# Second-layer experts of a two-layer diffusion backbone: 64 sorted rows, whole fp32 weight slabs, two column halves

## Chip, cores, metric

The kernel is written for one core of one Trainium2 chip. Times are device microseconds of a whole execution, the median of several runs; lower is better.

## What is computed

Two layers over 256 latent and 256 context rows of width 1024, everything in float32. A layer has token mixing (a gated linear recurrence, a pooling mixer, grouped-query attention and an output projection) and then a mixture of 16 experts, of which a router picks one group of four and two experts in it for each row. The experts are where the change lies:

```
for e in range(N_EXPERTS):                       # 16
    a = jax.nn.silu(h @ wg[e]) * (h @ wu[e])     # (N, 1024) @ (1024, 512), twice
    y = y + combine[:, e:e + 1] * (a @ wd[e])    # (N, 512) @ (512, 1024)
```

Layer 1 runs them on all 512 rows, the last layer on the 256 latent rows alone, as only these are an output. With two experts per row that makes 1024 and 512 (row, expert) pairs. The modulation (shift, scale, gate) of each layer comes from `silu(c) @ w_mod`, twelve slabs of 512 columns a layer.

## The kernel before

One program with a hand-written order on each of five engines, tied by counting semaphores. SyncE issues the weight loads from one queue, in order. `ring` holds two slabs of 2 MB (128 partitions x 16 KB) for `w_mod`, `w_in` and `w_out`; the first four `w_mod` slabs go to `early`, and the input rows (`x_sb`) are loaded between the second and third of them.

**Projection.** After the row norm, eight transposed chunks of the rows leave PSUM through modulation (L1082 on ScalarE, L1404 on VectorE), are rounded to fp32r (`h_hi`, `h_rounded`) and get a low part (`h_lo`, `h_rest`). `w_in` is split the same way (`in_rounded`, `in_rest`). Each product is three fp32r matmuls: high by high, high by low, low by high. The first group takes each chunk as its low part is ready; `group()` gives each group a PSUM bank.

**Sorted rows.** The router's results are turned into a slot for each (row, expert) pair; GpSimd scatters the rows to `X_s` in DRAM in order of expert (L561). `offs` holds each expert's first slot. Expert `e` takes the 128 slots from `offs[e]` on; results go to `Y_s` at the same slots, in order of expert, so that the next expert overwrites what the last one wrote past its own rows. If an expert has more than `LONG_FROM` = 128 rows, a serial loop behind `long_lists` does all experts again, tile by tile. At the end GpSimd gathers the two results of each row (L575), and they are weighted, multiplied by the gate and added.

**Experts.** Each has gate, up (1024 x 512) and down (512 x 1024), 2 MB each. SyncE loads them as six half slabs of 1 MB into the six buffers of `raw` (L419), each let go when the half slab six places before it has been used (`moe_used`). ScalarE rounds each half to `w_hi` (recorded at its helper, L1027) and VectorE takes the rest as `w_lo` (L1682). TensorE makes three matmuls of 128 rows by 512 columns for each product (`half_slab`, L956). The order is staggered: the next expert's gate stands around this one's transposes, and its up behind this one's down:

```
for e in range(NE):
    if e + 1 < NE:
        half_slab(e + 1, 0)
    act_transposed(e)
    if e + 1 < NE:
        half_slab(e + 1, 1)
    half_slab(e, 4)
    half_slab(e, 5)
```

Sorted rows come in as tiles of 128 (`tile_transposed`, `tile_kept`), the first three ahead of the first experts and the rest among them. `kept_busy(bank, n)` issues n matmuls whose results nothing uses. The four matmuls of `mod_slab` (L615) go to four 32-column groups of the array, those of L765 to two 64-column halves.

## Time and profile before

| | |
|---|---|
| median of 3 runs | 1370.77 us (1367.22 to 1377.81) |
| the profiled execution, its own time | 1368.54 us |
| its span, first to last instruction | 1366.9 us |
| mean granted TensorE clock, share of full | 0.937 |
| TensorE matmul busy | 1176.6 us (86%) |
| VectorE busy | 921.9 us (67%) |
| ScalarE busy | 705.8 us (52%) |
| GpSimd busy | 182.1 us (13%) |
| DRAM read, written | 300.28 MB, 26.25 MB |

Busy times are of one execution, taken by the hardware profiler. Matmuls overlap in the array, and a burst's busy time is less than the sum of its instructions' durations. A plain fp32 matmul appears as two matmul instructions. In the rows PE is TensorE, PEld its weight loads, DVE VectorE, ACT ScalarE, POOL GpSimd and SP SyncE.

### The profile page before, as it was taken

The page shows a single profiled execution, that of the slowest core. Times are in us where ns is not written, and L with a number is a line of the kernel's source. Part 1 is how long each engine was busy: PE and PEld are TensorE (multiplying, and loading weights), DVE is VectorE, ACT ScalarE, POOL GpSimd, SP SyncE. Part 2 cuts the span into 40 slices and gives each one's busy share as a digit, 9 for nine tenths or more (in the row PEclk, how much of TensorE's full clock was granted, in tenths as well). Part 3 has the DMA queues.
Part 4 walks back from the last instruction along what each step waited for, and adds up shares of the span by engine and source line. Part 5 has one row for each costly group of instructions (what it writes and reads, how often), then busy time and mean ns, then how long its engine had stood idle before and what let it go on. Part 6 is the DMA issues. An engine that isn't in the chain of part 4 may idle for free.

```text
span 1366.9 us, 16012 instructions
## 1 busy us (share of the span) xinstructions
PE 1176.6 (86%) x6086; PEld 895.0 (65%) x6086; DVE 921.9 (67%) x985; ACT 705.8 (52%) x776; POOL 182.1 (13%) x170
## 2 busy tenths in 40 slices
PE   6699979879987999999997597787985999999992
PEld 4488835564466788887777486544555788877771
DVE  1436286872264899999992736578445899998982
ACT  2433256620132888787772432355032878877760
POOL 0001160620002000000002010445002000000001
PEclk9799989999997999999998798899997999999996
DMA  9331335314255999999985031535634999999982
GB/s 378 126 124 62 129 133 185 124 62 185 76 233 190 356 416 403 376 395 386 384 339 201 30 124 62 200 124 185 249 121 151 350 383 394 393 382 382 371 315 108
DMA packets 47359, 327.60 MB, mean 240 GB/s; under 512 B 5280, under 2 KB 7584, under 8 KB 17328
## 3 DMA queue, kind: packets, MB, share of 16 engines
q1 hardware_dynamic: 39184, 297.15, 56.6%
q0 software_dynamic: 8096, 29.40, 5.5%
q8 instruction: 50, 0.82, 0.2%
q14 instruction: 29, 0.24, 0.0%
HBM read 300.28 MB, written 26.25 MB: 239 GB/s over the span
## 4 chain that ended last, share of the span: by engine, by line
PE 26%; DVE 17%; DMA 14%; issue 7%; ACT 5%; POOL 2%; DVEq 0%; ACTq 0%; POOLq 0%; PEldq 0%; SPq 0%
PE banks L956 17%; DMA arena<-in_moe_w_down 9%; DVE w_lo L1682 4%; DVE arena L1330 3%; PE banks L866 2%; DVE xs L1688 2%; PE banks L716 2%; DMA ring<-in_w_in 1%; ACT xs L1027 1%; DMA arena<-in_moe_w_up 1%; ACT w_hi L1027 1%; POOL expert_in L561 1%; PE banks L714 1%; DVE arena L1525 1%; ACT acs L1027 1%
## 5 line engine op out<-in xcount | busy, mean ns | idle before, releaser
L1682 DVE TENSOR_TENSOR w_lo<-arena,w_hi 128x2048 fp32r<-128x2048 f32 x192 | 431.7, 2284 | 31.4 <-ACT w_hi L1027 30.9
L1027 ACT ACTIVATE w_hi<-arena 128x2048 fp32r<-128x2048 f32 x192 | 367.7, 1918 | 136.6 <-DMA arena<-in_moe_w_down 43.5
L956 PE MATMUL banks<-w_hi,xs 128*128 128x512 f32 x1024 | 330.5, 393 | 0.6 <-DVE xs L1688 0.6
L956 PEld LDWEIGHTS banks<-w_hi,xs 128*128 128x128 f32 x1024 | 192.7, 188 | 39.8 <-DVE xs L1688 0.8
L956 PE MATMUL banks<-w_lo,xs 128*128 128x512 f32 x512 | 199.6, 390 | 0.0
L956 PE MATMUL banks<-w_hi,acs 128*128 128x512 f32 x512 | 174.4, 405 | 12.1 <-DVE w_lo L1682 6.9
L1027 ACT ACTIVATE arena<-banks 128x512 f32<-128x512 f32 (+3 forms) x108 | 60.2, 570 | 143.8 <-PE banks L716 32.4
L956 PEld LDWEIGHTS banks<-w_hi,acs 128*128 128x128 f32 x512 | 98.1, 192 | 47.6 <-DVE w_lo L1682 17.2
L956 PEld LDWEIGHTS banks<-w_lo,xs 128*128 128x128 f32 x512 | 96.3, 188 | 18.9
L956 PE MATMUL banks<-w_lo,acs 128*128 128x512 f32 x256 | 101.6, 397 | 0.0
L568 POOL DMA_DIRECT2D expert_out<-ring x32 | 17.2, 537 | 594.7 <-issue 594.7
L866 PE MATMUL banks<-ring,actT 128*128 128x512 f32 x192 | 85.9, 608 | 1.7 <-ACT actT L1027 1.1
L639 PE MATMUL banks<-first_c 128*128 128x128 f32 x512 | 74.2, 314 | 10.2 <-issue 5.1
L639 PEld LDWEIGHTS banks<-first_c 128*128 128x128 f32 x512 | 71.6, 228 | 16.5 <-issue 9.8
L716 PE MATMUL banks<-in_lo,h_hi 128*128 128x256 f32 (+1 forms) x224 | 69.7, 311 | 0.0
L866 PEld LDWEIGHTS banks<-ring,actT 128*128 128x128 f32 x192 | 37.1, 195 | 49.5 <-issue 47.8
L468 POOL TENSOR_TENSOR small<-small 128x4 f32<-128x4 f32 (+2 forms) x12 | 23.6, 1965 | 276.8 <-DVE small L1374 146.2
L1027 ACT ACTIVATE arena<-arena 64x512 f32<-64x512 f32 (+3 forms) x84 | 43.9, 533 | 30.3 <-DVE arena L1330 19.2
L1330 DVE TENSOR_TENSOR arena<-banks,mod 128x512 f32<-128x512 f32 x12 | 8.3, 692 | 73.4 <-PE banks L866 73.4
L1330 DVE TENSOR_TENSOR arena<-arena 128x512 f32<-128x512 f32 (+5 forms) x64 | 48.9, 764 | 11.9 <-ACT arena L1027 9.9
L956 PEld LDWEIGHTS banks<-w_lo,acs 128*128 128x128 f32 x256 | 49.3, 192 | 9.1
L806 PE MATMUL banks<-arena 128*128 128x256 f32 x168 | 41.6, 400 | 10.8 <-ACT arena L1027 10.8
...
## 6 DMA issues: line engine op xcount, KB each, us to landing
...
```

What stands on the lines that cost most here:

```text
L468: E.step(g.tensor_tensor(dst, src, mhalf[:, 0:src.shape[-1]] if len(src.shape) == 2 else mhalf[:, 0:src.shape[1] * src.shape[2]].rearrange ...
L561: g.indirect_dma_start(out=X_s, out_offset=bass.IndirectOffsetOnAxis(ap=idx[:, c, i:i + 1], axis=0), in_=rows[:, i, :], in_offset=None).th ...
L568: pool.dma_start(Y_s[bass.ds(at, P), :], y_e).then_inc(S["ystore"], 16)
L639: mm(ps[bank][:, 0:P], ident[:], ident[:], start=True, stop=True)
L716: last = mm(b[:, 0:tk[1] - tk[0]], a[u][:, j * P:(j + 1) * P], w[t][:, tk[0]:tk[1]], start=start, stop=stop)
L806: last = mm(level_bank(l, v, j)[:, c * 2 * P:(c + 1) * 2 * P].rearrange("p (a t) -> p a t", a=2), KP[v % 2][:, c, j * P:(j + 1) * P], QP[v ...
L866: last = mm(ps[g_ % 4][:], actT[:, k, i * P:(i + 1) * P], w[:, k, :], start=(k == 0), stop=(k == KD - 1))
L956: last = mm(bank, act2[:, a, ka, :], w[b][:, k, 512 * h:512 * h + 512], start=(ka == 0 and a + b == 0), stop=(ka == kk - 1 and a == 1))
L1027: return A(o, i, ACT.Copy)
L1330: E.step(v.tensor_tensor(o, a, b, op), name)
L1682: v.tensor_tensor(w_lo[:, i % 6], raw[:, i % 6, :], w_hi[:, i % 4].bitcast(f32), ALU.subtract).then_inc(S["w_rest"], 1)
L1688: v.tensor_tensor(xs[:, e % 2, 1], xT[:, :, bass.ds(at, P)], xs[:, e % 2, 0].bitcast(f32), ALU.subtract).then_inc(S["x_rest"], 1)
```

## The change

Layer 1's experts stay as they are. Layer 2's are written anew:

- Each expert takes 64 slots from `offs[e]` on, and `LONG_FROM` is 64 rows in this layer.
- Weights come as whole slabs of 2 MB into six buffers (`whole`), three in `arena`, one each over `actT`, `rows` and the first ring slab, loaded as these come free. They are used as they are, as plain fp32; the splits of this layer go.
- All four tiles of sorted rows are loaded and transposed ahead of the first expert (`rows_turned`, `rows_kept`), and VectorE copies the 64 rows of an expert together (`rows_taken`).
- Gate goes to partitions 0 to 63 and up to 64 to 127 of one bank, the matmuls in pairs; down's two column halves the same way.
- Order: gate and up, the product's transposes, down, and then the next expert.
- The result is 64 rows by 1024, stored with two DMAs; GpSimd waits for each expert's store ahead of the next.

Outside these: the input rows are loaded ahead of the first four `w_mod` slabs; ScalarE makes the squares ahead of the first copy of modulation parts; `w_in`'s first split and the evictions are in a new order; and the first two projection groups of each layer run together, the high parts of the rows first and the low parts at the end.

The diff, cut (removed lines of the old experts' code, which stays as it is for layer 1 with an indent, are left out):

```diff
+        SHORT = 64
+        xT_s = arena[:, 0:KD * (4 * P + SHORT)].rearrange("p (k n) -> p k n", k=KD)
+        xe_s = [arena[:, 4608 + D * t:4608 + D * t + D] for t in range(4)]
+        flat = ring[:].rearrange("p a b -> p (a b)")
+        xc = flat[:, SLAB:SLAB + 1024].rearrange("p (b k s) -> p b k s", b=2, k=KD)
+        acT = flat[:, SLAB + 1024:SLAB + 1536].rearrange("p (b k s) -> p b k s", b=2, k=KF)
+        sgl_s, act_s = flat[:, SLAB + 2048:SLAB + 2560], flat[:, SLAB + 2560:SLAB + 3072]
+        y_s = flat[:, SLAB + 3072:SLAB + 4096].rearrange("p (b n) -> p b n", b=2)
+        whole = ([arena[:, 9216 + SLAB * i:9216 + SLAB * i + SLAB] for i in range(3)]
+                 + [actT[:].rearrange("p a b -> p (a b)"), rows[:].rearrange("p a b -> p (a b)"), flat[:, 0:SLAB]])
+        SLABS = [(e_, m) for e_ in range(NE) for m in range(3)]
+        STORED = 16 * (NE + 1)
...
-        LONG_FROM = P
+        LONG_FROM = [P, SHORT]
...
-            return eng.If(n_max > LONG_FROM)
+            return eng.If(n_max > LONG_FROM[l])
...
+            sp.dma_start(x_sb[:], T["rows_in"].rearrange("p (i d) -> p i d", i=NT)).then_inc(S["x_in"], 16)
             for s in range(4):
-                if s == 2:
-                    sp.dma_start(x_sb[:], T["rows_in"].rearrange("p (i d) -> p i d", i=NT)).then_inc(S["x_in"], 16)
                 sp.dma_start(early[s], T["w_mod"][0, s].rearrange("p (k n) -> p k n", k=KD)).then_inc(es[s], 16)
...
+                else:
+                    def whole_loaded(i):
+
+                        e, m = SLABS[i]
+                        src = wts_e[m][e].rearrange("(p k) n -> p (k n)", k=KF if m == 2 else KD)
+                        sp.dma_start(whole[i % 6], src).then_inc(ml[i % 6], 16)
+
+                    sp.wait_ge(S["omix"], NT + tiles_of(1))
+                    for i in range(3):
+                        whole_loaded(i)
+                    slabs(RING_LOOP[1])
+                    sp.wait_ge(S["lpt"], NT + tiles_of(1))
+                    whole_loaded(3)
+                    sp.wait_ge(S["scat"], 16 * 2 * (NT + tiles_of(1)))
+                    for t in range(4):
+                        sp.dma_start(xe_s[t], X_s[t * P:(t + 1) * P, :]).then_inc(es[t], 16)
+                    whole_loaded(4)
+                    sp.wait_ge(S["slab_used"], RING_LOOP[1])
+                    for i in range(5, len(SLABS)):
+                        if i >= 6:
+                            e, m = SLABS[i - 6]
+                            sp.wait_ge(S["c_dn" if m == 2 else "c_gu"], e + 1)
+                        whole_loaded(i)
+                    sp.wait_ge(S["c_dn"], NE)
+                    sp.wait_ge(S["ystore"], STORED + 32 * NE)
                 with long_lists(sp, l):
...
+                    for e in range(NE):
+                        pool.wait_ge(S["y_a"], NE + e + 1)
+                        at = pool.value_load(offs[0:1, e:e + 1], min_val=0, max_val=4 * P)
+                        if e:
+                            pool.wait_ge(S["ystore"], STORED + 32 * e)
+                        for h in range(2):
+                            pool.dma_start(Y_s[bass.ds(at, SHORT), 512 * h:512 * h + 512],
+                                           y_s[64 * h:64 * h + 64, e % 2, :]).then_inc(S["ystore"], 16)
+                    pool.wait_ge(S["ystore"], STORED + 32 * NE)
...
+                    if q == 0:
+                        pair = [group(), group()]
+                        E.wait("xt_v", 4 * l + 1)
+                        for ki, k in enumerate(CHUNKS):
+                            h = k < 4
+                            if ki % 4 == 0:
+                                E.wait("in_rest", 10 * l + h + 1)
+                            E.next("h_round")
+                            for b, (c, j) in zip(pair, jobs):
+                                x = h_hi[:, k, j * P:(j + 1) * P]
+                                mm(b, x, in_hi(l, h)[:, k % 4, :], start=(ki == 0), stop=False)
+                                mm(b, x, in_half(l, h, in_lo)[:, k % 4, :], start=False, stop=False)
+                        for b, (c, j) in zip(pair, jobs):
+                            for ki, k in enumerate(CHUNKS):
+                                if b is pair[0]:
+                                    E.next("h_rest")
+                                last = mm(b, h_lo[:, k, j * P:(j + 1) * P], in_hi(l, k < 4)[:, k % 4, :], start=False, stop=(ki == KD - 1))
+                                if ki == 3 and (c, j) == jobs[-1]:
+                                    last.then_inc(S["in_used"], 1)
+                            last.then_inc(S["proj"], 1)
+                            gi += 1
+                        if len(jobs) == 2:
+                            pe.wait_ge(S["proj"], E.n["proj"])
...
+                    kept_busy(6, 12)
+
+                    def rows_turned(t):
+
+                        pe.wait_ge(es[t], 32)
+                        if t == 1:
+                            pe.wait_ge(S["mod_ev"], NMOD * L)
+                        if t >= 2:
+                            pe.wait_ge(S["x_tile"], sorted_tiles(0) + t - 1)
+                        for k in range(KD):
+                            last = tr(ps[4 + 2 * (t % 2) + k // 4][:, (k % 4) * P:(k % 4 + 1) * P], xe_s[t][:, k::KD], ident[:])
+                        last.then_inc(S["xtr"], 1)
+
+                    def landed(e, m):
+
+                        i = SLABS.index((e, m))
+                        pe.wait_ge(ml[i % 6], 16 * (NE + i // 6 + 1))
+                        return whole[i % 6].rearrange("p (k n) -> p k n", k=KF if m == 2 else KD)
+
+                    def gate_up(e):
+
+                        pe.wait_ge(S["x_rest"], NE + e + 1)
                         if e >= 2:
...
+                            pe.wait_ge(S["a_d"], NE + e - 1)
+                        w = [landed(e, m) for m in range(2)]
+                        for k in range(KD):
+                            for m in range(2):
+                                last = mm(ps[e % 2][64 * m:64 * m + 64, :], xc[:, e % 2, k, :], w[m][:, k, :], start=(k == 0), stop=(k == KD - 1))
+                        last.then_inc(S["c_gu"], 1)
+
+                    def act_turned(e):
+
+                        pe.wait_ge(S["a_d"], NE + e + 1)
+                        if e >= 2:
+                            pe.wait_ge(S["a_rest"], NE + e - 1)
+                        for k in range(KF):
+                            last = tr(ps[2 + e % 2][:, 64 * k:64 * k + 64], act_s[0:64, k::KF], ident[0:64, 0:64])
+                        last.then_inc(S["atr"], 1)
+
+                    def down(e):
+
+                        pe.wait_ge(S["a_rest"], NE + e + 1)
+                        if e >= 2:
+                            pe.wait_ge(S["y_a"], NE + e - 1)
+                        w = landed(e, 2)
+                        for k in range(KF):
+                            for h in range(2):
+                                last = mm(ps[4 + e % 2][64 * h:64 * h + 64, :], acT[:, e % 2, k, :], w[:, k, 512 * h:512 * h + 512],
+                                          start=(k == 0), stop=(k == KF - 1))
+                        last.then_inc(S["c_dn"], 1)
+                    for t in range(4):
+                        rows_turned(t)
+                    pe.wait_ge(S["x_tile"], sorted_tiles(0) + 4)
+                    for e in range(NE):
+                        gate_up(e)
+                        act_turned(e)
+                        down(e)
+                    pe.wait_ge(S["y_a"], 2 * NE)
...
-                if l == 0:
-                    mod_copy(0, 0)
...
                 if l == 0:
-                    for s in range(1, 4):
+                    for s in range(4):
                         mod_copy(0, s)
+                    in_rounded(0, 0)
                     E.wait("mod_ev", 4)
                 E.wait("xt", 2 * l + 1)
-                E.wait("xt", 2 * l + 2)
+
+                def h_evicted(k):
+
+                    for s in range(2):
+                        last = A(actT[:, k, SEQ * s:SEQ * s + SEQ].rearrange("p (i t) -> p i t", i=NT),
+                                 ps[k].rearrange("p (i s t) -> p i s t", i=NT, s=2)[:, :, s, :], ACT.Identity,
+                                 bias=modn[:, l, 0, k, s:s + 1], scale=modn[:, l, 1, k, s:s + 1])
+                    E.step(last, "xt_a")
...
+                h_evicted(4)
+                h_evicted(6)
+                E.wait("xt", 2 * l + 2)
+                h_rounded(4)
+                h_rounded(5)
+                h_evicted(2)
+                h_rounded(6)
+                h_rounded(7)
+                if l == 0:
+                    in_rounded(0, 1)
+                h_evicted(0)
+                for k in (2, 3, 0, 1):
+                    h_rounded(k)
...
+                    def rows_kept(t):
+
+                        act.wait_ge(S["xtr"], sorted_tiles(0) + t + 1)
+                        for h in range(2):
+                            last = copy(xT_s[:, 4 * h:4 * h + 4, t * P:(t + 1) * P], ps[4 + 2 * (t % 2) + h].rearrange("p (k s) -> p k s", k=4))
+                        E.step(last, "x_tile")
+
+                    def gate_silu(e):
+
+                        act.wait_ge(S["c_gu"], e + 1)
+                        if e:
+                            act.wait_ge(S["a_d"], NE + e)
+                        A(sgl_s[64:128, :], ps[e % 2][0:64, :], ACT.Silu).then_inc(S["silu"], 1)
+
+                    def y_kept(e):
+
+                        act.wait_ge(S["c_dn"], e + 1)
+                        if e >= 2:
+                            act.wait_ge(S["ystore"], STORED + 32 * (e - 1))
+                        copy(y_s[:, e % 2, :], ps[4 + e % 2]).then_inc(S["y_a"], 1)
+                    for m in ROUTER_MODS[l]:
+                        mod_copy(*m)
+                    for t in range(4):
+                        rows_kept(t)
+                    for e in range(NE):
+                        gate_silu(e)
+                        y_kept(e)
...
+                def h_evicted(k):
+
+                    for s in range(2):
+                        last = v.tensor_scalar(actT[:, k, SEQ * s:SEQ * s + SEQ].rearrange("p (i t) -> p i t", i=NT),
+                                               ps[k].rearrange("p (i s t) -> p i s t", i=NT, s=2)[:, :, s, :],
+                                               modn[:, l, 1, k, s:s + 1], modn[:, l, 0, k, s:s + 1], ALU.mult, ALU.add)
+                    last.then_inc(S["xt_v"], 1)
+                h_evicted(5)
+                h_evicted(7)
+                if l == 0:
+                    in_rest(0, 0)
+                h_rest(4)
+                h_rest(5)
+                h_evicted(3)
+                h_rest(6)
+                h_rest(7)
+                E.wait("xt", 2 * l + 2)
+                h_evicted(1)
+                if l == 0:
+                    in_rest(0, 1)
+                for k in (2, 3, 0, 1):
                     h_rest(k)
...
+                    def rows_taken(e):
+
+                        at = dve.value_load(offs[0:1, e:e + 1], min_val=0, max_val=4 * P)
+                        if e >= 2:
+                            dve.wait_ge(S["c_gu"], e - 1)
+                        v.tensor_copy(xc[:, e % 2], xT_s[:, :, bass.ds(at, SHORT)]).then_inc(S["x_rest"], 1)
+
+                    def gated(e):
+
+                        dve.wait_ge(S["silu"], NE + e + 1)
+                        if e:
+                            dve.wait_ge(S["atr"], NE + e)
+                        v.tensor_tensor(act_s[0:64, :], sgl_s[64:128, :], ps[e % 2][64:128, :], ALU.mult).then_inc(S["a_d"], 1)
+
+                    def act_kept(e):
+
+                        dve.wait_ge(S["atr"], NE + e + 1)
+                        if e >= 2:
+                            dve.wait_ge(S["c_dn"], e - 1)
+                        v.tensor_copy(acT[:, e % 2], ps[2 + e % 2][:, 0:KF * SHORT].rearrange("p (k s) -> p k s", k=KF)).then_inc(S["a_rest"], 1)
+                    for m in ROUTER_MODS[l]:
+                        mod_out(*m)
+                    dve.wait_ge(S["x_tile"], sorted_tiles(0) + 4)
+                    rows_taken(0)
+                    rows_taken(1)
+                    for e in range(NE):
+                        gated(e)
+                        act_kept(e)
+                        if e + 2 < NE:
+                            rows_taken(e + 2)
```

## Rows read from the trace of the kernel before

**Rows 1.** Windows: busy us (instructions) of each engine, clock, DMA share, GB/s

```profile
1100.00:1150.00 50.00, 49.90 (x224) 40.67 (x223) 47.63 (x30) 40.44 (x30) 1.06 (x2) 1.00 1.01 396
...
1250.00:1300.00 50.00, 48.56 (x214) 39.13 (x215) 44.81 (x27) 38.42 (x28) 1.59 (x3) 1.00 0.99 374
```

**Rows 2.** Groups of instructions, 1000 to 1366 us: busy, mean, idle

```profile
L1682 DVE TENSOR_TENSOR w_lo<-arena,w_hi 128x2048 fp32r<-128x2048 f32 x96 | 215.7, 2284 | 14.9 <-ACT w_hi L1027 14.8
...
L1027 ACT ACTIVATE w_hi<-arena 128x2048 fp32r<-128x2048 f32 x96 | 183.9, 1919 | 75.6 <-DMA arena<-in_moe_w_down 27.1 <-DMA expert_in<-rows,idx 19.3 <-DMA arena<-in_moe_w_up 17.1
```

**Rows 3.** SyncE's waits, 1000 to 1366 us: total us, times, longest

```profile
SPq L419 <- PE banks L956: 240.5, 90, 7.0
```

**Rows 4.** SyncE's DMA issues in order of time: start us, us, line, what

```profile
1041.35 0.33 SPq L422 DMA_DIRECT2D arena<-expert_in  x1
...
1225.44 3.56 SPq L419 DMA_DIRECT2D arena<-in_moe_w_gate  x2
...
1297.50 3.56 SPq L419 DMA_DIRECT2D arena<-in_moe_w_gate  x2
```

**Rows 5.** DMA totals, of 7 to 35 us and of 1240 to 1300 us

```profile
DMA packets 1219, 11.81 MB, mean 422 GB/s; under 512 B 111, under 2 KB 509, under 8 KB 525
...
DMA packets 3359, 22.45 MB, mean 374 GB/s; under 512 B 366, under 2 KB 366, under 8 KB 876
```

**Rows 6.** Timeline of TensorE, three bursts of plain fp32 matmuls

```profile
901.13 1.09 PE L765 MATMUL banks<-arena 128*64 128x128 f32 x16
...
974.43 14.00 PE L866 MATMUL banks<-ring,actT 128*128 128x512 f32 x32 [0.53 <-ACT actT L1027]
...
1003.11 1.92 PE L615 MATMUL banks<-ring,cmix 128*32 128x512 f32 x16 [0.40 <-PE banks L866]
```

**Rows 7.** Timeline, the last experts of layer 2

```profile
1320.43 0.58 ACT L1252 ACTIVATE ring<-banks 128x512 f32<-128x512 f32 x1
...
1330.71 0.68 DVE L1695 TENSOR_TENSOR ring<-ring,banks 128x512 f32<-128x512 f32 x1
...
1331.44 0.75 PE L964 MATMUL banks<-first_c,ring 128*128 128x128 f32 x4 [1.68 <-DVE ring L1695]
...
1340.95 0.69 DVE L1707 COPY ring<-banks 128x512 f32<-128x512 f32 x1 [7.40 <-PE banks L956]
```

**Rows 8.** Timeline of TensorE, the start of layer 2's experts

```profile
1044.53 1.97 PE L932 MATMUL banks<-first_c,arena 128*128 128x128 f32 x8 [10.11 <-DMA arena<-expert_in]
...
1050.83 0.49 PE L956 MATMUL banks<-w_hi,xs 128*128 128x512 f32 x1
```

**Rows 9.** Timeline, the start of layer 1

```profile
10.49 3.64 PE L615 MATMUL banks<-arena,cmix 128*32 128x512 f32 x16 [10.49 <-DMA arena<-in_w_mod]
...
20.25 1.06 ACT L1063 ACTIVATE arena<-x_sb 128x1024 f32<-128x1024 f32 x1 [5.40 <-DMA x_sb<-in_rows_in]
...
20.68 2.96 PE L615 MATMUL banks<-arena,cmix 128*32 128x512 f32 x16
...
24.97 0.60 ACT L1027 ACTIVATE parts<-banks 128x512 f32<-128x512 f32 x1
...
46.29 0.99 DVE L1404 TENSOR_SCALAR actT<-banks,modn 128x256 f32<-128x256 f32 x2
...
56.05 0.80 PE L716 MATMUL banks<-in_hi_a,h_hi 128*128 128x512 f32 x1 [8.01 <-DVE in_lo L1364]
...
70.53 0.39 PE L716 MATMUL banks<-in_hi_m,h_lo 128*128 128x512 f32 x1
```

**Rows 10.** Timeline of TensorE, layer 2, first two projection groups

```profile
777.44 0.76 PE L716 MATMUL banks<-in_hi_a,h_hi 128*128 128x512 f32 x1 [2.67 <-DVE h_lo L1398]
...
790.47 0.39 PE L716 MATMUL banks<-in_hi_m,h_lo 128*128 128x512 f32 x1
```

**Rows 11.** Windows of half a microsecond around the last down projection

```profile
1333.50:1334.00 0.50, 0.39 (x1) 0.40 (x2) 0.05 (x1) 0.00 (x0) 0.00 (x0) 0.54 0.00 0
...
1336.50:1337.00 0.50, 0.50 (x3) 0.40 (x2) 0.00 (x0) 0.00 (x0) 0.00 (x0) 0.54 0.00 0
```

455 lines of the change are left out of this document (218 added, 237 removed).

## The prediction

> **What bounds the kernel now.** I read five views, in this order.
>
> The windows come first. Between 1100 and 1300 us, in the second layer's experts, TensorE is busy 49.9 and 48.6 of 50 us at the full 2.4 GHz, VectorE 45 to 48, ScalarE 38 to 40, and the DMA engines have share 1.01 and 0.99 [rows 1]. Four resources stand near full there, so the busy shares alone don't say which of them binds.
>
> The groups of instructions say what fills them [rows 2]: each half slab of weights is split by ScalarE (96 x 1919 ns = 184 us) and VectorE (96 x 2284 ns = 219 us) into a high and a low part, and TensorE makes three fp32r matmuls of each product (L955), 72 per expert.
>
> The DMA queue's waits show SyncE waiting 240.5 us in 90 waits for matmuls at L956, that is for a buffer to come free [rows 3]. So the loads are let go by TensorE; but its issues of one expert's first slab are 18.0 us apart late in the stage ((1297.50 - 1225.44)/4, [rows 4]), and the DMA has no slack then. The DMA rows give its two speeds: 422 GB/s with nothing but loads running, 374 GB/s here, where each expert also stores 0.5 MB [rows 5]. One expert's weights are 3 x 2.097 = 6.29 MB, so 14.9 us at 422 GB/s. The reading: TensorE and the DMA both bind now, and the DMA floor, 15 to 18 us per expert, stays whatever is done to the engines. That limits what this change can bring.
>
> **The change part by part.**
>
> *TensorE per expert.* It goes from 72 fp32r matmuls to 16 (gate, up) and 8 (down) plain fp32 ones of 64 stationary columns, issued in pairs on the two column halves. A plain fp32 matmul over 512 columns is two instructions here, and 32 of them take 14.00 us, so 0.4375 us a pass and 0.875 us a matmul at full clock [rows 6]. Whether halves overlap: eight quarter-array fp32 matmuls (16 instructions) take 1.92 us, where one after the other they would take 7.0; and 16 instructions of L765, which pairs 64-column halves, take 1.09 us including the last one's run of 0.27, a pitch of 0.055 us [rows 6]. Both are the pattern of this change, so I take a pair at the price of one: 12 pairs x 0.875 = 10.5 us, 7.0 for gate and up and 3.5 for down. If the halves don't overlap it is 21.0.
>
> *The chain inside an expert.* Each expert is now finished before the next one's gate and up, so TensorE stands between gate/up and down: Silu 0.58, the product 0.68, four transposes 0.75 [rows 7], the copy of 128 x 256 at some 0.4 (estimate, half of the 128 x 512 copy's 0.69 in [rows 7] and a little), and four handovers of about 0.04: 2.6 us. Before, the next expert's first half slab lay there. Chain per expert: 7.0 + 2.6 + 3.5 + 0.1 = 13.2 us. This is below the DMA floor, so the gap costs nothing while the clock holds; if that cover is gone (a chain above the DMA's pace), each microsecond of it costs 16.
>
> *ScalarE and VectorE.* All 192 splits of this layer go; per expert ScalarE keeps Silu and one copy, VectorE the product and two copies, about 1.2 and 2 us. Neither is near the chain. In the ScalarE queue the copy of the result waits for down ahead of the next Silu; both depend on TensorE in that order, so nothing is held up. GpSimd now waits for the earlier expert's store before it issues the next; a store lands within one expert's time, and only the last one is on the path.
>
> *DMA pace.* Loads 14.9 us. The old 18.0 us less 14.9 leaves 3.1 us for a store of 0.52 MB: 1.24 for its bytes at 422 GB/s and 1.9 by which it slows the loads. The new store has half the bytes in as many rows. If the slowing goes away: 14.9 + 0.6 = 15.5. If it goes by the number of rows: 18.0. If it goes by bytes: 16.5. I take 16.6, as the bytes' price is the one the rows give a figure for; 15.5 and 18.0 are the bounds. Whole slabs instead of halves change no bytes; the queue then holds up to five transfers of 2 MB instead of about three of 1 MB, which can't slow it.
>
> *Start of the stage.* SyncE is let past the scatters at 1041.35 [rows 4]; I leave that time as it is. Six slabs (two experts) are there or under way by then instead of three. The first sorted tile is transposed 3.2 us later, 1044.53, 1.97 us at the low clock [rows 8]. Now four tiles are turned before any matmul: 4 x 2.0 = 8.0, last copies 1.1, gathering 64 rows 0.7: gate/up of expert 0 begins at 1054.4 (now the first matmul is at 1050.83). It starts at the low clock as `kept_busy` was dropped between the tiles: 7.0 + 1.7 = 8.7 us, so 1063.1. The six slabs and tiles (2.1 + 4.2 MB behind 1041.35) are in by about 1057, so the DMA idles until 1063.1, when the seventh slab may go. From there 42 slabs, 14 experts' worth, at 16.6 us, and 2 us to land: 1063.1 + 232.4 + 2 = 1297.5.
>
> *End of the stage.* The last up slab is in 5.0 us ahead of the last down slab; then 8.7 (a cold start) + 2.6 + 5.2 (down, partly cold): 1297.5 - 5.0 + 16.5 = 1309.0. Now the last copy starts at 1340.95 [rows 7]. What follows, 26.0 us to the end of the span (store, gather, combining, output), is unchanged but for a second store instruction. Gain: 31.9 us.
>
> *The first layer's start.* The input rows are loaded ahead of four 2 MB slabs. Now the first slab's matmuls start at 10.49 and the rows are there at 20.25, with the squares holding ScalarE until the copy at 24.97 [rows 9]. Now these trade places: rows at about 10, first slab 5.0 us later. The slab chain (matmul, copy, spread, `kept_busy`, second slab) shifts 5.0 and gets back 1.3 as the squares no longer stand before the second copy (23.64 to 24.97): the modulation is ready 3.7 us later. Behind it, the first split of `w_in` was made inside the row evictions, so the first projection matmul came 9.8 us after the first eviction (46.29 to 56.05) and the second group ended at 70.8 [rows 9]. Now ScalarE makes the split earlier, VectorE does its half right behind two evictions (2 x 1.0 + 2.3 = 4.3 us), and the two groups run together, high parts first: bound by VectorE (second split at 11.3, four low parts to 14.1, 16 matmuls), they end 18.7 us after the first eviction, against 24.5 now. Net -5.8 + 3.7 = -2.1. Bounds: -6 if the slab order costs nothing, +5 if the pairing gives nothing.
>
> *The second layer's projection* has the same pairing without the split; its two groups take 13.3 us from 777.44 [rows 10] for 48 x 0.2275 = 10.9 of matmul. Between 0 and -2.4; I take -1, since half of the slack is the cold clock.
>
> **Sum.** -31.9 - 2.1 - 1 = -35.0. The profiled execution took 1368.54 us (span 1366.9 and 1.6 around it), so 1333.5; the median of the runs is 2.2 above it: 1370.8 - 35.0 = 1336.
>
> **The rivals.**
>
> *The clock falls in the gap.* TensorE now stops for 2.6 us in each expert, with four short transposes in it, and again when it waits for the next slabs. Between the last gate/up of the present kernel and its down, 4 us with the same four transposes, the granted clock fell to half (0.54 over the half microsecond from 1333.50) and came back only at the end of that from 1336.50, after 3.3 us of matmuls [rows 11]. If it falls in every middle gap, down runs at 1.2 GHz (+3.5) and the head of the next gate/up too (+1.0): 13.2 + 4.5 = 17.7 us per expert, above the DMA's 16.6; 14 x 1.1 = 15, so 1351. Against it: the gap is shorter than the 4 us of the row. The Trainium skill, "TensorE: Matmul & The Clock Gate", section "HAM oscillation", says that a kernel whose burst for one weight tile is followed by a DMA wait loses the clock at every tile; [rows 11] agree that one gap suffices, and no row here shows a loop of them.
>
> *The halves run one after the other, or the clock stays low throughout.* Either makes a pair 1.75 us: 21.0 + 2.7 = 23.7 us per expert, TensorE bound. 16 x 23.7 from 1054.4 gives 1433.6, + 26.0 - 3 = 1457, and with 3.9 around the span 1460: slower. It decides from a pair of 1.27 us, where an expert takes 17.9 us ((1340.9 - 1054.4)/16). For it: no row has 64-column halves over 512 fp32 columns. Against: both rows of [rows 6].
>
> *The 64-row lists don't suffice.* The threshold for the long path falls from 128 to 64 rows. With the reference's inputs of seed 0 the fullest second-layer expert gets 62 rows, two short. If one had 65, the whole layer would be done again in the serial loop: 16 x (14.9 us of loads + 2 x 21 us of fp32 matmuls at least), over 900 us more. This is also the case in which the change doesn't do what it says.
>
> *The loads run at their undisturbed rate:* 15.5 per expert, -15: 1320.
>
> **How the numbers follow.** Forecast 0.70, clock 0.13, undisturbed loads 0.07, halves or low clock 0.05, long path 0.03, anything else 0.02. The range: from 1318 (15.5 per expert, and 2 more at the start) to 1358 (18.0 per expert, 14 x 1.4 = 20, and 2 at the start). It holds the first three cases. Within 1% (about what a measurement of this kernel can tell from no change) would be above 1357: the upper end of the forecast and of the clock case, 0.04. Slower 0.08, faster 0.88.
>
> **What would show each step.** Gate/up of one expert as 32 instructions in about 7 us and down in 3.5 at clock 1.00; a gap of 2.6 us between them; the DMA at share near 1 with TensorE idle some 3 us per expert; the first slab of an expert issued every 16.6 us; last down near 1306 with the start's 3 us taken off; VectorE and ScalarE under a third busy there; the first projection's two groups ending near 68.7. The prediction is wrong if pairs start 0.875 us apart by single passes, if the granted clock in the stage's windows is well under 1, or if the DMA has share under 0.9 while TensorE waits.

## The result and the profile after

The changed kernel takes 1308.51 us, the median of 4 runs (1302.54 to 1313.03). The kernel before, run beside it on the same chip, takes 1370.85 (4 runs). The ratio is 0.955, 95% interval 0.9514 to 0.9586: 62 us faster. The prediction said 1336, with a range from 1318 to 1358. The direction was right and the time lies below the range. The profiled execution shown below took 1302.54 us (span 1300.8), the fastest of its four, so totals read from it are some 6 us too kind; stages are better for comparing.

The windows of the second layer's experts, after (span, then busy us and instructions of TensorE, its weight loads, VectorE, ScalarE and GpSimd, clock, DMA share, GB/s):

```profile
1100.00:1150.00 50.00, 40.63 (x184) 14.35 (x182) 6.17 (x12) 4.15 (x7) 3.20 (x6) 0.97 1.01 427
1150.00:1200.00 50.00, 41.52 (x168) 14.49 (x164) 4.63 (x9) 3.56 (x6) 3.19 (x6) 0.90 1.01 427
1200.00:1250.00 50.00, 39.48 (x176) 14.71 (x176) 4.62 (x9) 4.15 (x7) 4.26 (x8) 0.97 1.01 427
```

Against [rows 1], TensorE, VectorE and ScalarE have all come down, and the rate of the DMA is flat at 427 GB/s where it was 396 and 374. The DMA share is 1.01 here, and it was 1.01 and 0.99 in [rows 1]: the engines were as busy by this column at 374 and 396 GB/s as they are at 427. That column was the trap of this case.

SyncE's issues of two experts, in order of time (start, us, engine and line, what):

```profile
1222.89 0.33 SPq L461 DMA_DIRECT2D arena<-in_moe_w_gate  x1
1223.26 0.43 SPq L461 DMA_DIRECT2D arena<-in_moe_w_up  x1
1230.74 0.33 SPq L461 DMA_DIRECT2D arena<-in_moe_w_down  x1
1238.21 0.33 SPq L461 DMA_DIRECT2D actT<-in_moe_w_gate  x1
```

The first slab of an expert is issued every 15.3 us (1238.21 - 1222.89), where [rows 4] had 18.0 and the forecast 16.6. Each expert moves 6.29 MB in and 0.26 MB out, 6.55 MB, which at 427 GB/s is 15.3 us. Nothing is left over for a slowing by the store.

One expert in the timeline:

```profile
1246.40 7.09 PE L1091 MATMUL banks<-arena,ring 128*64 128x512 f32 x32 [1.96 <-DMA arena<-in_moe_w_up]
1253.53 0.59 ACT L1453 ACTIVATE ring<-banks 64x512 f32<-64x512 f32 x1 [8.44 <-PE banks L1091]
1254.15 0.69 DVE L1922 TENSOR_TENSOR ring<-ring,banks 64x512 f32<-64x512 f32 x1 [12.67 <-ACT ring L1453]
1254.89 0.69 PE L1100 MATMUL banks<-first_c,ring 64*128 64x64 f32 x4 [1.40 <-DVE ring L1922]
1255.62 0.42 DVE L1929 COPY ring<-banks 128x256 f32<-128x256 f32 x1 [0.79 <-PE banks L1100]
1256.10 5.26 PE L1111 MATMUL banks<-arena,ring 128*64 128x512 f32 x16 [0.52 <-DVE ring L1929]
```

Gate and up take 7.09 us and the middle gap is 2.6 (1253.49 to 1256.10). Ahead of them TensorE had waited 1.96 us for the up slab (named in the first line): the loads bind. This down took 5.26 us; in 8 of the 16 experts it took 5.1 to 5.4 and in the other 8 it took 3.65, which is the clock falling in the gap. The chain is then 14.9 us instead of 13.3, still under the 15.3 of the loads, so it costs nothing here.

The two other stages that moved, after. First the start of layer 1:

```profile
47.05 1.90 DVE L1566 TENSOR_SCALAR actT<-banks,modn 128x256 f32<-128x256 f32 x4
...
48.87 2.28 DVE L1528 TENSOR_TENSOR in_lo<-ring,in_hi_a 128x2048 fp32r<-128x2048 f32 x1
...
51.25 0.77 PE L758 MATMUL banks<-in_hi_a,h_hi 128*128 128x512 f32 x1 [2.61 <-DVE in_lo L1528]
...
64.11 1.07 PE L764 MATMUL banks<-in_hi_m,h_lo 128*128 128x512 f32 x4
```

The first eviction came at 46.29 in [rows 9] and comes at 47.05 now, 0.8 later and not 3.7. The first projection matmul went from 56.05 to 51.25, and the first two groups end at 65.2 (64.11 + 1.07) in place of 70.9. Then the scatters ahead of layer 2's experts, on GpSimd's queue, after:

```profile
1017.35 1.11 POOL L598 DMA_INDIRECT expert_in<-rows,idx  x1 [24.16 <-DVE offs L1846]
1018.76 0.96 POOL L598 DMA_INDIRECT expert_in<-rows,idx  x1 [0.30 <-issue]
```

and the same two before, with the splits that VectorE made beside them:

```profile
1029.93 2.29 DVE L1682 TENSOR_TENSOR w_lo<-arena,w_hi 128x2048 fp32r<-128x2048 f32 x1
...
1030.75 2.46 POOL L561 DMA_INDIRECT expert_in<-rows,idx  x1 [24.16 <-DVE offs L1675]
...
1032.86 2.29 DVE L1682 TENSOR_TENSOR w_lo<-arena,w_hi 128x2048 fp32r<-128x2048 f32 x1
...
1033.51 2.48 POOL L561 DMA_INDIRECT expert_in<-rows,idx  x1 [0.30 <-issue]
```

By stages of the two profiles: the start of layer 1 is 5.7 us shorter (third `w_in` slab issued at 76.2, was 81.9); from layer 1's last store to layer 2's first expert slab 2.0; from that slab to the end of the scatters 2.5; from there to the end 50.2 (forecast 31.9). Layer 1's experts came out 5.7 us shorter, but over all 20 profiles of this study that unchanged stage is between 300 and 312 us in kernels of either kind, so I put it down to the one execution.

### The profile page after: what moved, and what is told of

It reads as the page before. It is cut to its first block, busy times and chain, and to the rows that moved or that the text cites. A ratio compares the mean times of both kernels' runs of the same rounds, so it can differ in the third digit from the quotient of the medians.

```text
span 1300.8 us, 14779 instructions
## 1 busy us (share of the span) xinstructions
PE 1088.9 (84%) x5678; PEld 738.0 (57%) x5678; DVE 683.3 (53%) x873; ACT 503.6 (39%) x648; POOL 190.2 (15%) x186
## 4 chain that ended last, share of the span: by engine, by line
PE 33%; DMA 15%; DVE 12%; issue 6%; ACT 4%; POOL 2%; ACTq 0%; DVEq 0%; POOLq 0%; SPq 0%; PEldq 0%
PE banks L1028 14%; DMA rows<-in_moe_w_up 9%; PE banks L1091 6%; DVE arena L1494 3%; PE banks L937 2%; DMA arena<-in_moe_w_down 2%; PE banks L1111 2%; DMA ring<-in_w_in 1%; PE banks L787 1%; DVE w_lo L1854 1%; PE banks L785 1%; DVE arena L1696 1%; POOL expert_in L598 1%; DVE rows L1740 1%; DMA expert_in<-rows,idx 1%
## 5 line engine op out<-in xcount | busy, mean ns | idle before, releaser
L1854 DVE TENSOR_TENSOR w_lo<-arena,w_hi 128x2048 fp32r<-128x2048 f32 x96 | 215.9, 2285 | 16.2 <-ACT w_hi L1158 16.1
L1158 ACT ACTIVATE w_hi<-arena 128x2048 fp32r<-128x2048 f32 x96 | 184.0, 1919 | 57.8 <-DMA arena<-in_moe_w_up 15.2
L1028 PE MATMUL banks<-w_hi,xs 128*128 128x512 f32 x512 | 165.5, 394 | 0.6 <-DVE xs L1860 0.6
L1028 PEld LDWEIGHTS banks<-w_hi,xs 128*128 128x128 f32 x512 | 96.4, 188 | 20.2 <-DVE xs L1860 0.8
L1028 PE MATMUL banks<-w_lo,xs 128*128 128x512 f32 x256 | 99.8, 390 | 0.0
L1028 PE MATMUL banks<-w_hi,acs 128*128 128x512 f32 x256 | 84.0, 394 | 3.4 <-DVE acs L1872 1.7
L687 PEld LDWEIGHTS banks<-first_c 128*128 128x128 f32 x488 | 66.7, 223 | 16.6 <-issue 9.8
L1091 PE MATMUL banks<-arena,ring 128*64 128x512 f32 x256 | 58.1, 607 | 8.8 <-DMA arena<-in_moe_w_up 6.1
L1091 PE MATMUL banks<-actT,ring 128*64 128x512 f32 x128 | 56.3, 593 | 3.3 <-DMA rows<-in_moe_w_up 3.3
L1028 PEld LDWEIGHTS banks<-w_hi,acs 128*128 128x128 f32 x256 | 48.0, 188 | 17.4 <-DVE w_lo L1854 5.1
L1091 PE MATMUL banks<-rows,ring 128*64 128x512 f32 x128 | 56.5, 594 | 0.0
L1158 ACT ACTIVATE arena<-arena 64x512 f32<-64x512 f32 (+3 forms) x84 | 43.7, 532 | 27.2 <-DVE arena L1494 16.6
## 6 DMA issues: line engine op xcount, KB each, us to landing
arena<-in_moe_w_gate SPq DMA_DIRECT2D x8, 2048.0 KB, 16.6
```

Of the source, the lines that this page charges most:

```text
L687: mm(ps[bank][:, 0:P], ident[:], ident[:], start=True, stop=True)
L1028: last = mm(bank, act2[:, a, ka, :], w[b][:, k, 512 * h:512 * h + 512], start=(ka == 0 and a + b == 0), stop=(ka == kk - 1 and a == 1))
L1091: last = mm(ps[e % 2][64 * m:64 * m + 64, :], xc[:, e % 2, k, :], w[m][:, k, :], start=(k == 0), stop=(k == KD - 1))
L1158: return A(o, i, ACT.Copy)
L1854: v.tensor_tensor(w_lo[:, i % 6], raw[:, i % 6, :], w_hi[:, i % 4].bitcast(f32), ALU.subtract).then_inc(S["w_rest"], 1)
```

## The experiments

The question is why the loads run at 15.3 us per expert and not at 16.6, and which part of the change brought what. "Pitch" is the mean distance between experts' down slabs as issued, about 1140 to 1250 us of each kernel's profile; the rate is that of the window from 1150 to 1250.

| kernel | median us | ratio to before (95%) | pitch us | GB/s |
|---|---|---|---|---|
| before | 1370.9 | | 17.6 | 387 |
| changed | 1308.5 | 0.951 to 0.959 | 15.3 | 427 |
| after_old_store | 1329.3 | 0.966 to 0.975 | 16.6 | 428 |
| after_half_rows | 1312.4 | 0.955 to 0.965 | 15.6 | 420 |
| after_shallow | 1309.9 | 0.951 to 0.960 | 15.4 | 427 |
| after_traffic | 1308.5 | 0.952 to 0.962 | 15.5 | 428 |
| after_all_four | 1327.0 | 0.963 to 0.973 | 16.8 | 421 |
| after_three_halves | 1310.6 | 0.948 to 0.958 | 15.7 | 417 |
| after_two_halves | 1330.3 | 0.964 to 0.979 | 17.1 | 384 |
| before_two_products | 1345.0 | 0.978 to 0.989 | 16.6 | 410 |
| before_short_store | 1358.8 | 0.989 to 0.997 | 17.3 | 379 |

One more word is needed: a dip. In windows of 2 us the rate of the kernel before falls once per expert, between 1150 and 1250 us to 221 to 262 GB/s, while the changed kernel stays at 410 or above.

**Four suspects, one by one.** The old kernel's store, its shorter rows, its fewer loads under way and its engines' traffic are put into the changed kernel, to see which brings the old pace back. The code is cut to what matters. First the store's form, 128 rows of 4 KB sent beside the new one:

```
+ pool.dma_start(Y_s[2 * TT:2 * TT + P, :], arena[:, 0:D]).then_inc(S["dum"], 16)
```

> The changed kernel with one transfer more per expert of layer 2: 128 rows of 4 KB (0.52 MB) to scratch rows of expert_out, the form that the store of the kernel before had. What this tells: the changed kernel loads at 427 GB/s without a dip and issues its slabs 15.3 us per expert apart; the kernel before took 18.0 us per expert, with a dip to 250 to 350 GB/s once per expert. Bytes alone: 6.29 MB of loads, 0.26 MB of store and 0.52 MB more at 427 GB/s are 16.6 us per expert, about 19 us in all over 15 experts (1328 us). Store slows the loads (the theory of the prediction's middle value, and my likeliest now): the dips come back, a further 2.1 us per expert (18.0 less 6.82 MB at 427 GB/s), so 18.6 us per expert and about 1355 us. If the pitch stays at 16.6, the store's form is not what slowed the loads before.

Measured: 1329.3 us, 16.6 us per expert, and no dip (lowest 371 GB/s).

```profile
1150.00:1250.00 100.00, 76.62 (x316) 27.15 (x314) 9.47 (x19) 7.11 (x12) 9.84 (x18) 0.91 1.01 428
```

My likeliest theory gave 1355 and fell. The 0.52 MB cost their bytes, 1.3 us per expert, and slowed no load.

The rows of the loads:

```
- sp.dma_start(whole[i % 6], src).then_inc(ml[i % 6], 16)
+ for h in range(2):
+     o = slice(h * (SLAB // 2), (h + 1) * (SLAB // 2))
+     sp.dma_start(whole[i % 6][:, o], src[:, o]).then_inc(ml[i % 6], 16)
```

> The changed kernel with each slab of layer 2's experts loaded as two transfers of 1 MB with rows of 8 KB, as the kernel before loaded them, in place of one of 2 MB with rows of 16 KB. Rows matter: the pitch of the slabs goes from 15.3 us per expert toward the 18.0 of the kernel before (1308 us toward 1345). Rows don't matter (likeliest): 15.3 us per expert, 427 GB/s, 1308 us within 1%.

Measured: 420 GB/s against 427, 15.6 us per expert: a loss of 1.6%, small, and not the old pace. The medians don't tell the two apart.

The number of slabs under way, with a wait added ahead of each load:

```
+ sp.wait_ge(ml[(i - 2) % 6], 16 * (NE + 1 * ((i - 2) // 6 + 1)))
  whole_loaded(i)
```

> The changed kernel in which SyncE waits for the landing of slab i-2 before it issues slab i of layer 2's experts, so that at most two slabs (4 MB) are under way; in the changed kernel a slab lands 18.5 to 23 us after its issue (four or five are queued), in the kernel before a half slab after 7 to 8 us (about 3 MB). Depth matters: the rate falls from 427 GB/s toward 380 and the pitch toward 18.0 us per expert (1345 us). Depth doesn't matter (likeliest): landings of about 10 us, 15.3 us per expert, 1308 us within 1%.

Measured: slabs land about 10 us after their issue (9.7 to 10.6) in place of 18 to 23, late in the stage; rate and time unchanged.

The engines' traffic (in short; two of ScalarE's copies stand ahead of the result's copy and three behind it):

```
+ for _ in range(5): v.tensor_tensor(arena[:, 4608:6400], arena[:, 0:1792], arena[:, 2048:3840], ALU.subtract)
+ for _ in range(5): copy(arena[:, 6656:8704], xT_s[0:2048 columns])
```

> The changed kernel with the traffic of the splitting that it dropped: per expert of layer 2 five copies of 128x2048 on ScalarE (1.92 us each before) and five subtractions of 128x1792 on VectorE (2.28 us for 2048 columns before), on rows that nothing reads afterwards, so that the two engines read and write SBUF as often per us as in the kernel before (six of each in 18 us). The engines' traffic slows the loads: a rate under 427 GB/s and more than 15.3 us per expert, up to 18.0 (1345 us). It doesn't (likeliest): 15.3 us per expert, 1308 us within 1%; a few us more are possible at the first six experts, where TensorE's chain of 13.2 us sets the pace and the products wait behind 2 us operations.

Measured: VectorE 75.6 of 100 us busy and ScalarE 68.1 (92.1 and 78.8 in the kernel before, 9.3 and 7.7 in the changed one), 428 GB/s, 1308.5 us: no effect.

All four together:

> The changed kernel with all four at once: rows of 8 KB, at most about 4 MB under way, the old store beside the new one, and the traffic of the splitting. Alone, the store cost 20.8 us (its bytes), the rows some 4 us (420 in place of 427 GB/s), the depth and the traffic nothing. If they only add up: 1334 us, 420 GB/s, no dips, 16.9 us per expert. If the dips need them together (a short queue of short rows that the store's packets get in between): 1350 us or more, 18.6 us or more per expert, with a dip per expert in the rate.

Measured: 1327.0 us, 421 GB/s, no dips (lowest 401). They only add up. So none of the four, in these forms, brings back the 374 to 396 GB/s, alone or together. The old store together with only two or three halves under way was not run.

**Was it TensorE?** The kernel before with less for TensorE (layer 2's experts leave out the product of the activations' low part):

```
- for a, b in ((0, 0), (0, 1), (1, 0)):
+ for a, b in ((0, 0), (0, 1), (1, 0))[0:3 - l]:
...
```

> The kernel before, in which layer 2's experts leave out the third product (the activations' low part by the weights' high part): 48 matmuls per expert in place of 72, with all loads, splits, stores and waits as they are. TensorE needs 48 x 0.227 = 10.9 us and some transposes in place of 16.3 and some. The loads were the bound before (what the prediction took): the pitch stays at 18.0 us per expert and the time at 1370 us, within 1%. TensorE was the bound and the loads only followed (a rival): the pitch falls to what the loads allow without the dips, 6.82 MB at 427 GB/s = 16.0 us per expert, which is 14 x 2.0 = 28 us (1342 us).

```profile
1150.00:1250.00 100.00, 78.64 (x312) 54.18 (x312) 97.53 (x61) 83.00 (x61) 3.19 (x6) 1.00 1.01 410
```

Measured: 26 us less. With the same loads and the same store the rate rose to 410 GB/s and the pitch fell from 17.6 to 16.6, where VectorE, 97.5 of 100 us busy with its splits, became the bound. The first theory (the loads are the bound) falls. The old 18.0 us was TensorE's: 72 matmuls that start 0.2275 us apart take 16.4 us, the transposes 0.75, together 17.1, and the rest is waits, where the trace names one, for splits. Between 1093 and 1161 us the experts of the kernel before came every 17.0 to 17.5 us, and only later every 18.0.

The kernel before with its store cut to 64 rows (`y_e[0:64, :]`):

> The kernel before, in which layer 2's store carries 64 rows (0.26 MB) in place of 128; nothing that the gathers read is lost, since no list of layer 2 is longer. The store causes the dips: they halve or go, and if the loads are the bound the pitch falls from 18.0 to 16.5 or so, down to the 17 us that TensorE needs (72 x 0.227 and the transposes): some 14 us (1356 us). The store has no part in it (the extra store in the changed kernel cost its bytes alone): dips as deep, 18.0 less 0.26 MB at 427 GB/s = 17.4 at best, 0 to 8 us (1362 to 1370 us).

```profile
1150.00:1250.00 100.00, 98.57 (x443) 81.20 (x443) 95.59 (x60) 80.58 (x59) 3.23 (x6) 1.00 0.99 379
```

Measured: 1358.8 us, between the two theories. The dips stayed (down to 221 GB/s), and the rate went down, not up: TensorE, 98.6 us busy, holds the pitch at 17.3, and fewer bytes pass in it. Where the 12 us (4 to 16 by the interval) come from is only partly seen. The profile is of the slowest of its six executions (1366.9 us); in it the 14 middle experts take 17.6 us each against 17.9, 4 us in all, and 3.4 us less pass between the issue of the last expert's down and the end. Why a shorter store quickens the old loop stays open.

**Too few loads under way.** The changed kernel with each half of a slab issued when the half two before it (or three before it) has landed:

```
+ j, g_ = divmod(2 * i + h - 2, 2)          # - 3 in after_three_halves
+ sp.wait_ge((ml, mh)[g_][j % 6], ...)      # that half's landing
  sp.dma_start(whole[i % 6][:, o], src[:, o]).then_inc((ml, mh)[h][i % 6], 16)
```

> The changed kernel with each slab from the seventh on loaded as two halves (1 MB, rows of 8 KB), and each half issued only when the half two before it has landed: 1 to 2 MB under way, against 2 to 4 MB in after_shallow (no loss) and 2 to 3 halves in the kernel before, where the rate dips once per expert. In the changed kernel's profile a slab of 2 MB that is loaded alone lands 7.5 to 8.8 us after its issue, 2.6 to 3.9 us more than its bytes take at 427 GB/s. Too little under way makes the dips (likeliest): two halves in flight over a turn of 2.5 + 2.6 to 3.9 us are 2.5 to 3.2 us per half, 15.6 to 19 us per expert, a rate of 340 to 410 GB/s and 1312 to 1360 us. Depth has no part even here: 15.6 us per expert as in after_half_rows, 1312 us.

> As after_two_halves (384 GB/s, 17.1 us per expert, 1330 us), but a half is issued once the half three before it has landed: 2 to 3 MB under way, the depth that the kernel before had between 1190 and 1240. Turn of 2.5 + 2.6 to 3.9 us: three halves need 1.7 to 2.1 us each, under the 2.5 that the bytes take, so the depth is just enough if the halves are issued on time: 420 GB/s, 15.6 us per expert and 1312 us (likeliest). If the kernel before's depth makes its dips by itself, the rate is under 410 GB/s with a dip per expert and the time over 1320 us; if not, its dips came from slots that TensorE freed late and unevenly.

Windows from 1150 to 1250 us, with two halves:

```profile
1150.00:1250.00 100.00, 78.79 (x302) 27.03 (x300) 9.26 (x18) 6.52 (x11) 5.32 (x10) 0.84 0.99 384
```

and with three:

```profile
1150.00:1250.00 100.00, 79.07 (x326) 28.63 (x328) 10.79 (x21) 7.30 (x13) 6.39 (x12) 0.92 1.01 417
```

Two halves bring the dips back and cost 22 us; three cost nothing that can be measured. (With two the rate falls to 188 to 205 GB/s three times between 1150 and 1250; with three its lowest is 377.) In the kernel before, the issue and landing times show two or three halves under way, and two just ahead of a dip. So its dips fit loads that TensorE lets go too late; that each dip had this cause isn't shown, as the deeper queue can't be given to the kernel before (its six buffers are all in use). Look at the share: 0.99 at 384 GB/s.

**The order of the experts.** The next expert's gate and up put back ahead of an expert's transposes and down:

```
- for e in range(NE):
-     gate_up(e)
+ gate_up(0)
+ for e in range(NE):
+     if e + 1 < NE:
+         gate_up(e + 1)
      act_turned(e)
      down(e)
```

> The changed kernel with the next expert's gate and up ahead of an expert's transposes and down, as in the kernel before. It hides the 2.6 us between up and down, so TensorE needs 10.5 us per expert in place of 13.2, but the loads take 15.3. The loads are the bound (likeliest): 15.3 us per expert, 1308 us within 1%. If the new order was worth something by itself (slots freed in the order in which the loads want them), the pitch rises above 15.3.

Measured: 1326.7 us (ratio to before 0.959 to 0.969), 18 us more than the changed kernel, where I had expected none. SyncE's issues:

```profile
1194.94 0.33 SPq L461 DMA_DIRECT2D arena<-in_moe_w_down  x1
1195.32 0.43 SPq L461 DMA_DIRECT2D actT<-in_moe_w_gate  x1
1195.79 0.43 SPq L461 DMA_DIRECT2D rows<-in_moe_w_up  x1
1214.06 0.33 SPq L461 DMA_DIRECT2D ring<-in_moe_w_down  x1
1214.43 0.43 SPq L461 DMA_DIRECT2D arena<-in_moe_w_gate  x1
1214.91 0.64 SPq L461 DMA_DIRECT2D arena<-in_moe_w_up  x1
```

A down slab that has long landed now keeps its buffer until the next expert's up slab has come and been used. SyncE takes the buffers in turn, so the gate's and up's wait behind it and three loads go out at once, up to 19 us apart; in between the queue runs low:

```profile
1170.00:1180.00 10.00, 9.48 (x38) 3.32 (x36) 0.85 (x2) 0.00 (x0) 0.00 (x0) 0.84 1.02 434
1180.00:1190.00 10.00, 9.41 (x44) 3.22 (x40) 0.69 (x1) 1.19 (x2) 1.06 (x2) 1.00 0.70 266
```

The order is worth nothing to TensorE and 18 us to the loads.

**Do the halves run beside each other?** Gate's eight matmuls ahead of up's eight, and down's halves likewise (the two loops exchanged):

> The changed kernel with the order of the matmuls of a pair taken apart: all eight of the gate's before the eight of the up (and all of down's first half before the second), so that neighbours go to the same 64 columns of the array. In the changed kernel a pair starts within 0.04 us of each other and takes 0.875 us. If the two halves of a pair run beside each other only when they alternate (the prediction's rival): 24 x 0.875 + 2.6 = 23.7 us per expert, TensorE is the bound again, 15 x 8.4 = 126 us more than the changed kernel (1435 us), and the loads' rate falls to 280 GB/s. If a matmul of 64 columns takes 0.44 us by itself: no change, 1308 us.

Measured, one run: 1394.0 us, 19.8 us per expert. Slower by 85 us, not 126. The starts around the end of one expert:

```profile
1207.14 0.64 PE L1091 MATMUL banks<-arena,ring 128*64 128x512 f32 x1
1207.56 0.59 PE L1111 MATMUL banks<-ring 128*64 128x512 f32 x1
1207.62 0.59 PE L1091 MATMUL banks<-arena,ring 128*64 128x512 f32 x1
1207.99 0.59 PE L1111 MATMUL banks<-ring 128*64 128x512 f32 x1
```

Instructions on one column half start 0.43 us apart, one after the other. But where the work changes from one half to the other, the last four instructions on the old half and the first four on the new one run beside each other, as here down's last (L1111) and the next gate's first (L1091). The same is seen from gate to up and from down's first half to its second. Three changes of 4 x 0.43 us save 5.2 of the 23.7 us, which leaves 18.5; experts took 18.4 or 20.1 us, by the clock of down. So nearly all of a long run on one half is serial, and the prediction's pair at the price of one needs matmuls that alternate.

**Which part brought what.** The kernel before with the experts' part alone, then with everything else alone:

> The kernel before with the change of layer 2's experts alone (whole slabs, 64 rows, two halves, and the order), without the paired projection groups and the earlier load of the input rows. By the stages of the two profiles, the experts' part is worth 50.2 us, the start of layer 1 3.6 and layer 2's projection 2.0: 1318 to 1321 us here. If the 5.7 us of layer 1's experts and 2.5 us of the scatters were the change's doing and not one execution's, they must come with one of the two parts; with neither, the whole effect of 62 us is 50 + 6 and the rest the difference between executions.

> The kernel before with everything of the change but layer 2's experts: the input rows loaded ahead of the modulation slabs, the evictions and splits of the first projection in the new order, and the first two projection groups paired. Across the ten profiles so far, layer 1's X rows are loaded at 428 to 433 us without this part and at 419 to 424 us with it, and the stage from layer 1's last store to layer 2's first expert slab takes 237.5 to 242 us without and 235.6 to 238 us (once 243) with it: 9.6 + 3 us = 12 to 13 us less than the kernel before, 1358 us. What the prediction gave this part was 2.1 + 1 us (1367 us). The scatters' 2.5 us came with the experts' part (experts_only), so they don't come here.

Measured: experts alone 1318.6 us, ratio 0.963 (0.958 to 0.968), 52 us of gain; the rest alone 1357.1, ratio 0.990 (0.983 to 0.996), 14 us, where the forecast had 3. The sum, 66, is the whole effect of 62 within the intervals. The scatters' 2.5 us came with the experts' part: the first two took 1.11 and 0.97 us in experts_only, 2.45 and 2.48 in front_only.

The changed kernel with the input rows loaded behind the second modulation slab again:

> The changed kernel with the load of the input rows back behind the second modulation slab. The prediction held that the earlier load makes the modulation 3.7 us later, and that the pairing gives 5.8 us. If that were so, this kernel would be 3 to 4 us faster than the changed one. If the earlier rows give TensorE work while it would wait for slabs, and with it the clock (granted 0.91 against 0.80 over the first 60 us in the two profiles), it is 2 to 5 us slower: the third w_in issue goes from 76 to 78 to 81 us. I take the second.

Measured: 1313.7 us (0.953 to 0.965), third `w_in` issue at 84.3. This tells less than I meant it to: in the changed kernel ScalarE makes the squares of the rows first, so it stood idle until the rows came (its first square starts at 20.16 there, at 10.14 in the changed kernel) and the first modulation copy went from 18.83 to 24.88. The early load and the new order belong together; the experiment doesn't price one of them.

**The ends of the stage.** Expert 0 started before tiles 2 and 3 are turned, and the last expert's gate and up loaded as halves:

> The changed kernel with its two ends shortened. At the start expert 0's gate and up need only the first tile of rows, so they go ahead of the transposes of tiles 2 and 3: they begin 3 to 5 us sooner (1037.7 in the changed kernel's profile), and since every load from the seventh on waits for a slot that they free, the last load lands that much sooner. At the end the last expert's gate and up are loaded as halves in the order gate, up, gate, up, so that half of their matmuls is done when the rest lands: 3.5 us less after the last load. If the loads bind from the first freed slot on and the last load's landing binds the end: 7 us less than the changed kernel, 1301 us. If something else binds at either end (rows of expert_in, the rate of the loads): 0 to 4 us.

```profile
1030.64 3.68 PE L1082 MATMUL banks<-first_c,arena 128*128 128x128 f32 x16 [7.48 <-DMA arena<-expert_in]
1035.13 9.13 PE L1107 MATMUL banks<-arena,ring 128*64 128x512 f32 x32 [0.81 <-DVE ring L1934]
1044.18 2.06 PE L1082 MATMUL banks<-first_c,arena 128*128 128x128 f32 x16
1050.48 0.71 PE L1116 MATMUL banks<-first_c,ring 64*128 64x64 f32 x4 [4.24 <-DVE ring L1941]
```

Measured: 1304.0 us, ratio 0.944 to 0.955, not told apart from the changed kernel. Gate and up of expert 0 did end 4 us sooner, but the rest of tiles came between them and down, whose buffer came free no sooner, and the last load landed 240.8 us after the load of tile 0 where the changed kernel has 241.1. At the end the last gate and up had their first halves early, but TensorE was still at the expert before: its own chain of 13.3 to 14.9 us was next.

> As both_ends, and further the sixth slab loaded before the scatters (its slot is free by then) and TensorE kept busy with throwaway matmuls from the scatters' end, so that expert 0's gate and up don't run at half clock (8.7 us in the changed kernel against 7.0). If the first freed slots bind: 1.5 to 2 us less than both_ends, 1299 us. If the loads already queue without a gap from the scatters on: nothing.

Measured: 1303.4 us (0.943 to 0.954): expert 0's gate and up at full clock (7.09 us), given back by the throwaway matmuls that held tile 0.

Then tiles 1 to 3 in the gaps of experts 0 to 2:

> The changed kernel in which only tile 0 of the rows is turned ahead of expert 0's gate and up, and tiles 1 to 3 in the gaps of 2.6 us between up and down of experts 0 to 2 (expert e reads no row past 64 (e + 1)). Gate and up of expert 0 then end 15 to 17 us after the load of tile 0 in place of 21.0, and down 22 to 25 us after it in place of 30.3. If the release of the slots sets the start of the stage: the loads run without a gap from there, the last lands 233 to 236 us after the load of tile 0 in place of 241.1 (both_ends 240.8), 5 to 8 us less: 1301 to 1304 us. If the loads' pace over the whole stage is what counts and the start is made up by queueing later: 241 us again, 1308 us.

> As tiles_in_gaps, with the sixth slab loaded ahead of the scatters and ten throwaway matmuls ahead of tile 0, so that expert 0's gate and up run at full clock (7.0 to 7.1 us in both_ends_warm against 9.1 in both_ends). If the slots' release sets the start: 1 to 3 us less than tiles_in_gaps. If the throwaway matmuls make tile 0 late (by 3.4 us in both_ends_warm) that is given back: no difference.

Measured: 1306.2 us (0.950 to 0.956) and 1304.3 (0.950 to 0.956). The last load lands 238.9 and 237.5 us after tile 0's, 2.2 and 3.6 us less than in the changed kernel, where I had expected 5 to 8. By these two profiles the release of the first buffers counts, for less than I had expected. None of the four is shown to beat the changed kernel: the expected 5 to 7 us lie near what these intervals can tell.

## Why the prediction was wrong

*TensorE per expert, the middle gap:* right. 7.0 to 7.1 us, 3.65 where the clock held, gap 2.6, handovers of 0.04.

*DMA pace, the step that failed.* The prediction took the old 18.0 us per expert as the loads' own, subtracted 14.9 for their bytes and blamed the remaining 3.1 us on the store ("1.9 by which it slows the loads"). The loads took 18.0 because TensorE let them go at that pace. The store costs its bytes alone (after_old_store). What the stage had to be priced at was all bytes at the undisturbed rate: 6.55 MB at 422 GB/s of [rows 5] is 15.5, at the 427 measured 15.3. The fourth rival had this with a chance of 0.07, and its 1320 was still 11 us too long.

The stage saved 50.2 us where the forecast had 31.9, 18.3 more. The pace made 14.3 of these: from the seventh slab's issue to the last landing it took 220.1 us in place of 234.4. The other terms were near: the seventh slab went out 21.0 us after the scatters were passed (forecast 21.8), and the last copy came 8.6 us after the last landing (forecast 11.5: both the cold start of the last gate and up and the half-cold down stayed away). Run by themselves, the experts' part gave 52 us against 31.9, and the rest 14 against 3.1.

The evidence for this step was misread at one place. "The DMA has no slack then" rested on the share of 0.99 in [rows 1], and the two rates of [rows 5], 422 and 374 GB/s, were put down to the store. The same view had TensorE busy 49.9 and 48.6 of 50 us, which is what one expects if it sets the pace. SyncE's waits for buffers ([rows 3]) decide nothing either way. From 1100 to 1250 us, before and then after:

```profile
SPq L419 <- PE banks L956: 133.1, 52, 3.2
...
SPq L461 <- PE banks L1091: 73.9, 10, 8.7
SPq L461 <- PE banks L1111: 62.2, 10, 7.2
```

It waited 133 and 136 of 150 us for TensorE, in the kernel that TensorE binds and in the one that the loads bind. What differs is the rate, how long a slab is under way (6.4 to 8.8 us for a half slab before; 18 to 23 us for a slab after, with four or five queued), and that TensorE itself waits for slabs only in the changed kernel. The Trainium skill, "Perfetto Trace Analysis", section "Engine Utilization", puts a lone core's ceiling at the 16 DMA engines, about 435 GB/s together. The trace agrees, with 427 to 429 GB/s wherever enough was queued in rows of 16 KB; by that page 374 GB/s was not a DMA at its limit.

*Start of layer 1.* The pairing was right (two groups 18.1 us after the first eviction, forecast 18.7). The modulation came 0.8 later, not 3.7: only the first two slabs landed later (at 14.9 and 19.8), the fourth landed at 29.7 as before, and TensorE had been behind the landings anyway (the second slab had landed at 15.3 in the kernel before, and its matmuls start at 20.68 in [rows 9]). The new place of this stage gave 14 us in front_only (5 to 24) against 3 foretold; the profiles place 5 to 10 of them ahead of layer 1's experts and some 2 in layer 2's projection, and the rest is not placed.

*The scatters* were left as they are and gained 2.5 us. The prediction left the time of their end as it was, though the change takes away the splits that ran beside them.

*Clock in the gap:* the rival's mechanism is real, in 8 of 16 experts. Down took 1.5 to 1.7 us more in these, where the rival had 3.5, and the next gate and up ran at full clock. All four experts whose gate and up had waited 1.65 to 1.96 us for a slab are among the eight. The price was hidden, as 14.9 is under 15.3. The Trainium skill, "TensorE: Matmul & The Clock Gate", section "HAM oscillation", has a kernel that loses the clock at every weight tile, by a wait for DMA behind each burst; here it was lost at half of the experts.

*The order,* which the prediction priced at nothing beyond the gap, is what keeps the loads queued (after_old_order). It cost the forecast nothing, as the forecast assumed a full queue.

*Start and tail of the stage:* gate and up of expert 0 began 12.3 us after the scatters were passed (forecast 13.05) and took 8.69 (8.7); the tail, from the start of the last copy to the end of the span, was 25.7 us (26.0):

```profile
1275.12 0.60 ACT L1158 ACTIVATE ring<-banks 128x512 f32<-128x512 f32 x1 [5.69 <-PE banks L1111]
```
